# Bridge chunks in the order middle first, loaded inside the scans; the join's inputs loaded inside the expert loop; the last output gate in two halves

## The edit

The bridge takes the chunks in the order 2, 3, 4, 5, 0, 1, 6, 7. Those first four are loaded by GpSimd's queue while the scans still run, into the bottom of SBUF, where the scans' activations lie; the scans' operand tensor is laid out anew so that its lower half of rows is free by then. ScalarE and VectorE of the bridge work on the four chunks step by step instead of in pairs. In the last block of the experts the sync queue loads the first two weights of the mixers and the residual `x1`, each into room that freed weight slots leave or that is kept for it. In the tail the last gate product is made in two halves of 256 tokens, and the last norm is made on a column of token sums, by halves.

```diff
+CHUNKS = (2, 3, 4, 5, 0, 1, 6, 7)
...
-        hs = s.sb("hs", [P, 2, KD, TOT], F32R)
+        hs = s.sb("hs", [P, KD, 2, TOT], F32R)
...
+                pool.wait_ge(Z.taken, len(Z.pieces))
+                lin.over(pool)
+                for j in (1, 2, 0, 3):
+                    c = CHUNKS[j]
+                    for d, steps in enumerate((c + 1, NCX - c)):
+                        pool.wait_ge(mem.stored[d], 16 * steps)
+                    for x, k in enumerate(("og", "om")):
+                        pool.dma_start(C["early"][j][:, :, x * BANK:(x + 1) * BANK], R[k][:, c * CH:(c + 1) * CH, :].rearrange("d p n -> p d n")).then_inc(C["early_in"][j], 16)
...
-        self.out = [t.sb(f"out{j}", [P, 2, D]) for j in range(self.NO)]
+        t.sb("out", [P, self.NO, 2, D])
+        self.out = self.C["early"]
...
+    def quarter(self, c, q):
+
+        at = CHUNKS[4 * c + 2 * q] * CH
+        return slice(at, at + 2 * CH)
+
+    def pieces(self, x):
+        return x.rearrange("p (q t) -> p q t", t=2 * CH)
+
+    def quarters(self, x, c):
+
+        first, second = (CHUNKS[4 * c + 2 * q] // 2 for q in range(2))
+        return self.pieces(x)[:, first:second + 1:second - first]
...
-        chunk = lambda c: [R[k][:, c * CH:(c + 1) * CH, :].rearrange("d p n -> p d n") for k in ("og", "om")]
+        chunk = lambda c: [R[k][:, CHUNKS[c] * CH:(CHUNKS[c] + 1) * CH, :].rearrange("d p n -> p d n") for k in ("og", "om")]
...
-            if c >= self.NO:
-                sp.wait_ge(self.turned, c - self.NO + 1)
+            sp.wait_ge(self.turned, c - self.NO + 1)
...
-                sp.dma_start(self.gate[:, 4 * x:4 * x + 4], R["z_g"].rearrange("n p t -> p n t")[:, 4 * x:4 * x + 4, self.half(c)]).then_inc(self.gate_in[x], 16)
+                for q in range(2):
+                    sp.dma_start(self.gate[:, 4 * x:4 * x + 4, q * 2 * CH:(q + 1) * 2 * CH], R["z_g"].rearrange("n p t -> p n t")[:, 4 * x:4 * x + 4, self.quarter(c, q)]).then_inc(
+                        self.gate_in[x], 16)
...
-            sp.dma_start(self.x1[u % self.NT][:], A["xT"][:, u % KD, self.half(u // KD)]).then_inc(self.x1_in[u % self.NT], 16)
+            sp.dma_start(self.pieces(self.x1[u % self.NT][:]), self.quarters(A["xT"][:, u % KD], u // KD)).then_inc(self.x1_in[u % self.NT], 16)
...
         sp.dma_start(self.gn[:], A["mix_g"]).then_inc(self.gn_in, 16)
-        outs(0)
-        outs(1)
         gates(0)
-        outs(2)
-        outs(3)
         sp.dma_start(self.gain[:, 0, :], A["norm2_g"]).then_inc(self.g_in, 16)
         sp.dma_start(self.w[:], A["router_w"]).then_inc(self.g_in, 16)
...
-        square(0)
-        root(0)
-        square(1)
-        root(1)
+        for c in range(4):
+            square(c)
+        for c in range(4):
+            root(c)
         gates(0, 0)
-        square(2)
         gates(0, 1)
-        square(3)
         gains(0)
-        root(2)
-        root(3)
         round_(0)
...
-            dve.wait_ge(self.o_in[c], 32)
+            dve.wait_ge(self.C["early_in"][c] if c < self.NO else self.o_in[c], 32)
...
         add(0)
+        add(1)
         reduce(0)
-        add(1)
-        norm(0)
+        add(2)
         reduce(1)
-        norm(1)
-        prologue()
-        add(2)
         add(3)
         reduce(2)
         reduce(3)
+        for c in range(4):
+            norm(c)
+        prologue()
         gate(0)
-        norm(2)
         gate(1)
         low(0)
-        norm(3)
         gate(2)
         low(1)
         gate(3)
...
                 after = sp.value_load(owner[0:1, bass.ds(b + 1, 1)], min_val=0, max_val=NE - 1)
                 unit(b * 3 + 4, 1, after, 1)
                 unit(b * 3 + 6, 0, after, 2)
+                for n in range(2):
+                    sp.dma_start(C["ring"][:, n], A["w_ug"][n]).then_inc(C["ring_in"][n], 16)
+                x1 = R["x1"].rearrange("k p t -> p k t")
+                sp.wait_ge(left, last * 12 + 10)
+                sp.dma_start(C["x1"][:, KD // 2:KD], x1[:, KD // 2:KD]).then_inc(C["x1_in"], 16)
+                sp.wait_ge(left, last * 12 + 12)
+                sp.dma_start(C["x1"][:, 0:KD // 2], x1[:, 0:KD // 2]).then_inc(C["x1_in"], 16)
...
+        early = nc.alloc_sbuf_tensor_at("early", [P, 4, 2, D], F32, offset=nc.sbuf_base)
+        C["early"] = [early[:, j] for j in range(4)]
...
-        self.x = q.sb("x", [P, KD, SEQ])
+        q.sb("x", [P, KD, SEQ])
+        self.x = C["x1"]
...
-        self.residual(sp, 0)
-        sp.wait_ge(self.got[0], 32)
-        self.residual(sp, 1)
-        sp.wait_ge(self.got[3], 32)
-
-    def residual(self, sp, q):
-        cut = slice(q * 2 * P, (q + 1) * 2 * P)
-        sp.dma_start(self.x[:, :, cut], self.R["x1"].rearrange("k p t -> p k t")[:, :, cut]).then_inc(self.x_in[q], 16)
 
     def load_rest(self, sp):
-        self.residual(sp, 2)
-        self.residual(sp, 3)
         for n, g in enumerate(("g_mlp", "g_ple", "g_final")):
             sp.dma_start(self.gains[:, 1 + n, :], self.A[g]).then_inc(self.g_rest, 16)
...
-                                              in_offset=bass.IndirectOffsetOnAxis(ap=self.dest[:, t, k:k + 1], axis=0)).then_inc(self.got[t % self.NR], 16)
+                                              in_offset=bass.IndirectOffsetOnAxis(ap=self.dest[:, CHUNKS.index(t), k:k + 1], axis=0)).then_inc(self.got[t % self.NR], 16)
...
-            if t % 2 == 0:
-                dve.wait_ge(self.x_in[t // 2], 16)
+            if t == 0:
+                dve.wait_ge(self.x_in, 32)
...
-                F.load(sp, 0)
-                F.load(sp, 1)
...
-        ring = s.sb("raw", [P, 2, D]), s.sb("whigh", [P, 2, D], F32R), s.sb("wlow", [P, 2, D], F32R)
+        ring = C["ring"], s.sb("whigh", [P, 2, D], F32R), s.sb("wlow", [P, 2, D], F32R)
...
-            for k in range(KD):
-                w = [self.wide(a, r)[:, k * P:(k + 1) * P] for a in range(2)]
-                mm = product3(self.nc, self.bank(self.gate(r)), w, [a[:, k, c * BANK:(c + 1) * BANK] for a in self.h], k == 0, k == KD - 1)
-            mm.then_inc(self.g_used, 1)
+            parts = [(r, slice(0, BANK))] if r < self.GATES - 1 else [(r + x, self.last(x)) for x in range(2)]
+            for q, cut in parts:
+                if q > r:
+                    start(self.gate(q))
+                for k in range(KD):
+                    w = [self.wide(a, r)[:, k * P:(k + 1) * P] for a in range(2)]
+                    mm = product3(self.nc, self.bank(self.gate(q))[:, cut], w, [a[:, k, c * BANK:(c + 1) * BANK][:, cut] for a in self.h], k == 0, k == KD - 1)
+                mm.then_inc(self.g_used, 1)
             if r == 0:
                 self.sum(pe, 3)
             if r == KD + 1:
                 self.sum(pe, 4)
-        self.sum(pe, 5)
+        pe.wait_ge(self.meant, 5)
+        start(self.gate(self.GATES + 3))
+        for x in range(2):
+            pe.wait_ge(self.gathered, 6 * (KD - 1) + x)
+            for t in (2 * x, 2 * x + 1):
+                mm = self.nc.tensor.matmul(self.last_sums(x)[:, t % 2:t % 2 + 1], self.acc[5][:, t * P:(t + 1) * P], self.C["ones"][:, 0:1], start=True, stop=True)
+            mm.then_inc(self.sums, 1)
+        for x in range(2):
+            pe.wait_ge(self.inverted, 6 + x)
+            for t in (2 * x, 2 * x + 1):
+                mm = self.nc.tensor.matmul(self.bank(self.last_spread(x))[:, t * P:(t + 1) * P], self.col[:, t:t + 1].broadcast_to([P, P]), self.C["ident"][:],
+                                           start=True, stop=True)
+            mm.then_inc(self.spread, 1)
 
...
-        root(5)
+        act.wait_ge(self.told, self.GATES - 2)
+        for x in range(2):
+            cut = self.last(x)
+            act.wait_ge(self.g_used, self.GATES + x)
+            S.activation(self.sg[1][:, cut], self.bank(self.last_gate(x))[:, cut], ACT.Sigmoid).then_inc(self.gated, 1)
+            if x == 0:
+                act.wait_ge(self.told, self.GATES)
+                act.wait_ge(self.gathered, 6 * (KD - 1) - 2)
+                S.activation(self.sq[5][1][:, cut], self.X(KD - 1, 1)[:, cut], ACT.Square).then_inc(self.squared, 1)
+        for x in range(2):
+            act.wait_ge(self.meant, 6 + x)
+            S.activation(self.col[:, 2 * x:2 * x + 2], self.col[:, 2 * x:2 * x + 2], ACT.Sqrt).then_inc(self.rooted, 1)
...
+        def tell(r, cut, i):
+            dve.wait_ge(self.gated, i + 1)
+            V.tensor_tensor(self.sg[r % 2][:, cut], self.sg[r % 2][:, cut], self.pw[r % 4][:, cut], ALU.mult).then_inc(self.weighed, 1)
+            dve.wait_ge(self.weighed, i + 1)
+            at = self.X(r % KD, r // KD)[:, cut]
+            V.tensor_tensor(at, at, self.sg[r % 2][:, cut], ALU.add).then_inc(self.told, 1)
+
+        def gather_last(x):
+            dve.wait_ge(self.squared, 6 * KD + x)
+            dve.wait_ge(self.gathered, 6 * (KD - 1) - 1)
+            cut = self.last(x)
+            V.tensor_tensor(self.acc[5][:, cut], self.acc[5][:, cut], self.sq[5][1][:, cut], ALU.add).then_inc(self.gathered, 1)
+
```

(89 more changed lines are left out.)

24 lines of the change are left out of this document (12 added, 12 removed).

## The computation

```python
def mixer_output(gla_h, ml_h, gg, mo, gla_norm_g, ml_norm_g, w_out, dtype):
    gla_o = head_rmsnorm(gla_h, gla_norm_g) * jax.nn.silu(gg)
    ml_o = jax.nn.sigmoid(mo) * head_rmsnorm(ml_h, ml_norm_g)
    return jnp.concatenate([gla_o, ml_o], axis=-1).astype(dtype) @ w_out
...
    x = x + g1x * mixer_output(gla_hx, ml_hx, gg_x, mo_x, gla_norm_g, ml_norm_g, w_out, x.dtype)
    x = x + g2x * hier_moe(modulate(rmsnorm(x, norm2_g), sh2x, sc2x), rg_w, rg_b, re_w, re_b, e_w_in, e_w_out)
...
    return rmsnorm(x, final_norm_g)          # end of the first block
...
    h = rmsnorm_2(x, g_mix[l])
    u = h @ w_in[l]                          # start of the second block
...
    ple_gate = jax.nn.sigmoid(rmsnorm_2(x, g_ple[l]) @ w_ple_gate[l])
    x = x + (p[l] @ w_ple[l]) * ple_gate
    return rmsnorm_2(x, g_final)
```

## Baseline

| | before |
|---|---|
| median of 3 runs | 3763.68 us (3761.33 to 3770.95) |
| the profiled execution | 3759.49 us |
| its span | 3757.7 us |
| TensorE matmuls busy | 3470.7 us, 92% of the span |
| VectorE busy | 2396.5 us, 64% |
| ScalarE busy | 1559.5 us, 42% |
| GpSimd busy | 1119.3 us, 30% |
| HBM over the span | 188 GB/s |

### Its profile

The page is one execution under the profiler, slowest core; times in us unless marked ns, Lnnn a source line. Parts: engine busy times, 40 slices in busy tenths (PEclk is TensorE's granted clock), DMA queues, the critical chain, the costliest instruction groups (busy, mean ns, idle before and its releaser), DMA issues. The chain is left out here.

```text
span 3757.7 us, 44006 instructions
## 1 busy us (share of the span) xinstructions
PE 3470.7 (92%) x16270; PEld 2767.9 (74%) x16270; DVE 2396.5 (64%) x2810; ACT 1559.5 (42%) x2179; POOL 1119.3 (30%) x667
## 2 busy tenths in 40 slices
PE   7899988597999999969889899999999989999997
PEld 3678877475788888757677667777787878878876
DVE  5569657647888888767656232222246488877778
ACT  4322234455777777635222222222332342234443
POOL 1232220143211111043321212212343455545543
PEclk9899998798999999989999999999999999999999
DMA  5312246647999999754421311112253534488854
GB/s 206 100 51 82 96 149 205 230 143 304 400 403 402 403 406 408 292 215 147 147 96 57 127 50 62 66 53 71 93 192 138 190 107 154 154 294 271 264 166 137
DMA packets 224394, 707.28 MB, mean 188 GB/s; under 512 B 26896, under 2 KB 61504, under 8 KB 208608
## 3 DMA queue, kind: packets, MB, share of 16 engines
q1 hardware_dynamic: 183616, 611.98, 44.8%
q10 hardware_dynamic: 31200, 64.28, 4.6%
q0 software_dynamic: 9408, 28.74, 2.0%
HBM read 564.02 MB, written 140.89 MB: 188 GB/s over the span
## 5 line engine op out<-in xcount | busy, mean ns | idle before, releaser
L84 PE MATMUL m_b<-b_high,b_whigh 128*128 128x512 f32 x1088 | 454.2, 417 | 10.7 <-POOL b_wlow L2762 7.3
L85 PE MATMUL m_b<-b_rest,b_whigh 128*128 128x512 f32 x1088 | 427.0, 392 | 0.0
L86 PE MATMUL m_b<-b_high,b_wlow 128*128 128x512 f32 x1088 | 426.6, 392 | 0.0
L2760 POOL TENSOR_TENSOR b_whigh<-b_raw,m_one 128x1024 fp32r<-128x1024 f32 x77 | 152.2, 1977 | 868.9 <-PE m_b L86 756.2
L84 PEld LDWEIGHTS m_b<-b_high,b_whigh 128*128 128x128 f32 x1088 | 206.5, 190 | 65.2 <-issue 11.0
L85 PEld LDWEIGHTS m_b<-b_rest,b_whigh 128*128 128x128 f32 x1088 | 206.7, 190 | 50.7 <-issue 8.4
L86 PEld LDWEIGHTS m_b<-b_high,b_wlow 128*128 128x128 f32 x1088 | 206.0, 189 | 44.7
L84 PE MATMUL t_b<-b_high,b_whigh 128*128 128x512 f32 x552 | 219.6, 398 | 17.6 <-POOL b_wlow L4142 9.7
L84 PE MATMUL zs_z<-zs_hs,zs_high 128*128 128x512 f32 (+1 forms) x584 | 228.0, 390 | 8.6 <-DVE zs_hs L298 8.0
L2809 ACT ACTIVATE m_ob<-m_b 128x512 f32<-128x512 f32 x120 | 71.1, 596 | 378.2 <-PE m_b L86 351.6
L85 PE MATMUL zs_z<-zs_hs,zs_high 128*128 128x512 f32 (+1 forms) x584 | 220.1, 377 | 0.0
(11 more groups left out here) (741 smaller groups left out, 9075.1 us busy)
## 6 DMA issues: line engine op xcount, KB each, us to landing
moe_raw<-in_expert_w SPq DMA_DIRECT2D x77, 2048.0 KB, 10.1
moe_late_rows<-in_expert_w SPq DMA_DIRECT2D x37, 2048.0 KB, 10.6
t_raw<-in_w_ff SPq DMA_DIRECT2D x192, 256.0 KB, 3.5
b_raw<-in_w_ug SPq DMA_DIRECT2D x60, 512.0 KB, 4.6
hid<-t_x SPq DMA_DIRECT2D x96, 256.0 KB, 2.3
b_raw<-hid SPq DMA_DIRECT2D x76, 256.0 KB, 4.3
yrows<-ex_y ACTq DMA_DIRECT2D x37, 512.0 KB, 11.4
gates<-m_ob SPq DMA_DIRECT2D x32, 512.0 KB, 2.9
```

What stands on the lines that cost most here:

```text
L84: nc.tensor.matmul(out, w[0], x[0], start=first, stop=False)
L85: nc.tensor.matmul(out, w[0], x[1], start=False, stop=False)
L86: return nc.tensor.matmul(out, w[1], x[0], start=False, stop=last)
L2760: g.tensor_tensor(W.high[j][:], W.raw[j][:], W.one[:].broadcast_to([P, D]), ALU.mult).then_inc(W.rounded, 1)
```

## A guess before measuring

TensorE was taken to bound the kernel on the whole, with the change acting where it waits: bridge, join and last norm. Together 28.5 us less, minus 2 for colliding loads, gave 3763.7 - 26.5, about 3737 us, range 3726 to 3751.

## Measured

The kernel now needs 0.64% less time.

The changed kernel takes 3739.64 us (median of 4 runs, 3738.11 to 3741.09), the kernel before 3762.99 us beside it (3761.33 to 3770.95). The ratio is 0.9936, with a 95% interval of 0.9922 to 0.995, so 23.35 us are gone. What the traces account for is 18.3 us.

A forecast was written before the change was run, and what follows sets the result against it.

The forecast's parts named there:

- The adds start 5 us earlier: Bridge entry: with four chunks already in SBUF, VectorE's adds, which first waited 9.08 us for loads, start some 5 us earlier.
- The gates end 13 us earlier: Bridge: ScalarE's two table loads and gates stay, and end about 13 us earlier.
- 18.1 us from there to the projection become 14: Bridge, first gated chunk to first projection: 18.1 us become 14 without the norms of chunks 2 and 3 in between.
- the 17 us that were put: Bridge: the first projection starts about 17 us earlier, and the second half of the chunks moves along with it.
- The join, 7 us: Join: the 5.43 us residual wait goes, and expert rows alone on the queues save 1.5 us; sum 7 us.
- The tail, 4.5 us: Last norm: 3.35 us reciprocal shrinks, half the 5.39 us scaling overlaps second-half sums, smaller instructions give part back; 4.5 us.
- 2 us off for loads that collide: Scans and experts: 2 us taken from the gain for early loads colliding with those stages' own loads.
- The sum: Whole kernel: 28.5 us less, minus 2 for collisions, so 3763.7 - 26.5, about 3737 us.
- The strongest way to the other side: Early loads delay scans and expert-row stores by what they save, bridge stays bound by ScalarE's gates: 3766 us; slower given 0.03.

## Review

### Why the prediction was right, and which terms of it were off

It forecast 3737 us (3726 to 3751), faster with a chance of 0.88; the kernel takes 3739.64 us instead of 3762.99.

**The main cause** is the entry of the bridge. From its first instruction to its first projection the kernel before takes 50.87 us and the changed one 33.63 us, 17.24 us less, out of 26.2 us that three stretches gain by the traces. It needs both halves of the change. With the early loads of the four middle chunks put back into the bridge, the stretch took 47.3 us and the kernel 0.9967 of the time before; with the old order of the norms, constants and gates put back it took 42.8 us and 0.9965; with both put back 51.1 us and 0.9974, where the changed kernel beside it had 33.5 us and 0.9948. By the medians that last pair differs by 9.3 us and by its two profiled spans by 15.0, so the size of the gain is known from the stretch and less well from the whole time. So the loads alone bring 8.3 us, the order alone 3.9, and 5.4 us come only when both are there: the new order gathers the sums of four chunks ahead of the gates, which pays only when the chunks are there, and early chunks are of full use only when no constants and gates stand between them.

- **The adds start 5 us earlier.** Right: VectorE's idle time ahead of them was 9.08 us and is 3.58 us, of the barrier alone.
- **The gates end 13 us earlier.** Right in size: ScalarE's last work on the gates starts 16.8 us after the bridge's start and not 30.1, and the first gated chunk comes after 19.6 us and not 32.7. But it was put down to the early data, and these bring 8.1 of the 13 us alone (24.6 us with the old order put back). The other 5 need the order, which was credited only with what lies behind the first gated chunk.
- **18.1 us from there to the projection become 14.** Right: 14.02 us. This is the part that the order brings alone (14.11 us with the early loads undone). With the two terms before it this gives the 17 us that were put, from the stage's own start. By the clock of the whole span the projection is only 15.5 us earlier, since the scans ended 1.7 us later.
- **The join, 7 us** (5.4 for the residual's wait, 1.5 for expert rows that have the queues for themselves). Mis-sized: 4.06 us. The wait of 5.43 us for the residual did go, and came back (5.28 us) when the join loaded it itself again. But the 1.5 us for expert rows did not come: ScalarE waits 9.91 to 11.21 us for the first of them in the six profiles without the residual's load beside them, and 10.11 and 10.26 us in the two with it. The step that failed is that the residual's load held them up. Of 4.6 us gained up to the first scaled half, 4.06 were left at the join's end, and putting the load back there returned only 2.5 of them.
- **The tail, 4.5 us.** Right in size: 4.92 us, and with the old tail put back the last stretch took 19.5 us again instead of 15.2. The reciprocal did shrink, from 3.35 to 0.16 us, and the time from the last scaling to the end grew by 1.15 us. But half of the scaling was to overlap the second half's sums, and two of sixteen instructions did. The gain came ahead of the scaling, whose bulk starts 6.2 us sooner after the last product: the first half's gate and squares run beside the second half's product, and mean, root and reciprocal on columns are short. So the size is in part luck.
- **2 us off for loads that collide.** The size can't be told wrong, and the place was half right. Beside the early loads the scans' last two steps took 34.6 to 35.4 us, without them 31.5 to 34.0, so the loads cost 0.6 to 4.0 us there. The residual's load cost the last expert block nothing: that block was just as long without it. What the prediction had not seen is 2.7 us in the third expert block, in every kernel but the one before: GpSimd's work for a row gather fell behind a subtraction of VectorE and was done some 2 us later in its block (3.8 us behind the hidden product of the block instead of 1.6), TensorE started on the rows 1.1 us later, and after that longer wait it ran at a granted clock of 0.83 instead of 1.00, which cost the other 1.65 us. And 1.6 us in the last block, where it ran at 0.81 over 9 us instead of 1.00.
- **The sum.** 26.5 us were forecast, 23.35 measured by the medians, 18.3 in the profiled pair. Of the last, 2.63 us are a loss in the 2,046 us between the join and the last gate, which the change hardly touches (0.3 us for a product in halves); a second profile of the same kernel has 2045.33 us there, less than the 2046.30 before, and the other five have 2046.4 to 2049.0. That is the spread of single executions, and it limits what one pair of profiles can say of a few microseconds.

The strongest way to the other side, that early loads delay the scans and the rows' stores by as much as they save, did not come: at most 4.0 us against 8.3 that the loads save alone and 13.7 that they save beside the new order. Its other half, that the bridge stays bound by ScalarE's gates, came close to a tie: VectorE reached the first gated chunk without a wait, its last constant done at 705.77 us and ScalarE's gates at 705.56. Three of the small constants took 0.96 to 1.00 us there, where such an instruction had taken 0.17, while GpSimd worked on its share of the gates (699.84 to 705.28 us).

### What to carry to other kernels

When a stage begins with a wait for loads and then has small constants and table loads between its chunks, move the loads and the order together, and test the corners: here each half alone brought 4 to 8 us and both 17.6. Choose the order of the chunks by when their producers finish them, so that the first half of the next stage can be loaded under the producer's last steps. Look at stages that the change was not meant to touch, too: here a block further down lost 2.7 us, even with both changes of the bridge undone, because an instruction had just missed its gap and TensorE's clock fell behind the longer wait.

### What the runs showed of the hardware

- An indirect DMA's issue on GpSimd took 1.02 us when it began 0.07 us ahead of a 2.3 us two-input instruction of VectorE, and 2.88 us when it began 0.29 us behind one. It was done 0.88 us behind that instruction's end. In the block that took these rows the kernel lost 2.7 us: 1.1 by their later arrival and 1.65 by TensorE's clock.
- In that block TensorE waited 1.83 us for the rows in the kernel before and went on at a granted clock of 1.00 over 8.12 us; in the changed kernel it waited 2.96 us and had 0.83 over 9.77 us. All seven profiles of the changed kernel and its variants have waits of 3.0 to 3.3 us there and clocks of 0.83 or less.
- VectorE's constants of 128x8 and 128x4 elements took 0.96 to 1.00 us while GpSimd's scaling of the gates ran, and 0.17 us in the kernel before without it. GpSimd's four instructions took 5.44 us there, and 4.03 us before.
- Behind the same pattern of work with short waits, TensorE's clock fell in some kernels and not in others. In the last expert block the matmuls began 0.43 us apart (1.2 GHz) for about 3 us, with a granted clock of 0.81 over 9 us, in the changed kernel and with the join's loads undone, and stayed at 1.00 in the kernel before and with the old tail; all four have the same waits of 0.78 and 1.49 us ahead of them. The DMA traffic beside it (10 or 250 GB/s against 29 or 262) made no difference. It moved the end of the block by 1.6 us. The Trainium skill, in "TensorE: Matmul & The Clock Gate", section "What's actually happening", has two states, 1.2 and 2.4 GHz, set by how busy the array has been; the spacings of 0.43 and 0.23 us in this block agree with two states.
- The kernel before, unchanged, took 3762.99, 3757.8 and 3760.26 us as a median on its three occasions, so effects under 5 us had to be read from stretches of the traces and from ratios to runs beside them.
